# Copies, additions and a weight split reordered around the last attention and output product of a 256-token model

## The edit

The values of tile 1 go to two banks (v1 and v1_rest), each with its own copy, and the second copy is waited for only before the fifth head. The output product of bank out0 starts on the chunks of the first four heads and waits for the others behind them. VectorE scales the rows of tile 0 ahead of the addition of out3, and the warming products ahead of the transposes go from 6 and 4 to 0 and 8. VectorE makes the low part of the first down block (`low_down(2, 0, ...)`) ahead of the additions, no longer in the first step of the MLP, whose first pass is therefore taken out of its loop.

```diff
@@ -73,7 +73,7 @@
     ("sfx0", 3), ("sfx1", 0), ("sfx2", 1), ("sfx3", 2),
     ("z4", 6), ("z5", 7), ("z6", 5), ("z7", 4), ("gl1", 0),
     ("rg0", 1), ("rg1", 2), ("ig0", 3), ("ig1", 0), ("v0", 6),
-    ("sfx4", 7), ("sfx5", 5), ("sfx6", 4), ("sfx7", 7), ("v1", 1),
+    ("sfx4", 7), ("sfx5", 5), ("sfx6", 4), ("sfx7", 7), ("v1", 1), ("v1_rest", 5),
     ("att0", 2), ("att1", 3),
     ("out0", 0), ("out1", 1), ("out2", 6), ("out3", 4),
     ("n2T0", 2), ("n2T1", 3), ("n2T2", 7), ("n2T3", 5),
@@ -714,7 +714,7 @@
             sp.dma_start(w_out[:, 0:4, :], wo[:, 0:4, :]).then_inc(wout_in, 16)
             sp.dma_start(w_out[:, 4:6, :], wo[:, 4:6, :]).then_inc(wout2_in, 16)
 
-            sp.wait_ge(*full("v1", NL))
+            sp.wait_ge(*full("v1_rest", NL))
             sp.dma_start(w_out[:, 6:KD, :], wo[:, 6:KD, :]).then_inc(wout2_in, 16)
 
             def load_up(c, s):
@@ -1224,9 +1224,12 @@
             copy_values(0)
             for h in range(ST_GROUP, ST_H):
                 weight_part(h)
+            act.wait_ge(*full("v1", NL))
+            nc.scalar.copy(st_v[:, 1, 0:256], bank("v1")[:, 0:256]).then_inc(*took("v1"))
             act.wait_ge(lru_m2, 1)
             nc.scalar.activation(lruT, lruT, ACT.Sqrt).then_inc(lru_sq, 1)
-            copy_values(1)
+            act.wait_ge(*full("v1_rest", NL))
+            nc.scalar.copy(st_v[:, 1, 256:512], bank("v1_rest")[:, 0:256]).then_inc(*took("v1_rest"))
             for n in range(2):
                 act.wait_ge(*full(f"att{n}", NL))
                 nc.scalar.copy(XT[:, 2 * n:2 * n + 2, :], bank(f"att{n}")[:, :]).then_inc(*took(f"att{n}"))
@@ -1812,13 +1815,16 @@
                                  ).then_inc(*made(f"ssq{n}"))
 
             def values(t):
-                pe.wait_ge(*free(f"v{t}", l))
                 for u in (8, 9):
+                    job, half = ("v1_rest", 0) if (t, u) == (1, 9) else (f"v{t}", u - 8)
                     unit_ready(u)
-                    ins = product(tile_of(f"v{t}", u - 8), [pair for k in range(KD) for pair in (
+                    if half == 0:
+                        pe.wait_ge(*free(job, l))
+                    ins = product(tile_of(job, half), [pair for k in range(KD) for pair in (
                         (XTH[:, k, token(t)], PH[u % 3][:, k, :]), (XTH[:, k, token(t)], PL[u % 3][:, k, :]),
                         (XTL[:, k, token(t)], PH[u % 3][:, k, :]))])
-                ins.then_inc(*made(f"v{t}"))
+                    if t or u == 9:
+                        ins.then_inc(*made(job))
 
             def z_of(h):
                 job, part = f"z{h}", slice((h % 2) * HD, (h % 2 + 1) * HD)
@@ -1864,9 +1870,11 @@
             for h in range(ST_GROUP, ST_H):
                 suffix_of(h)
             values(1)
-            for t in range(T):
-                pe.wait_ge(*read(f"v{t}", l))
+            pe.wait_ge(*read("v0", l))
+            pe.wait_ge(*read("v1", l))
             for h in range(ST_H):
+                if h == ST_GROUP:
+                    pe.wait_ge(*read("v1_rest", l))
                 job = f"att{h // 4}"
                 if h % 4 == 0:
                     pe.wait_ge(*free(job, l))
@@ -1875,17 +1883,20 @@
                 ins = weighted_values(dst, st_v[:, 0, h * HD:(h + 1) * HD], st_v[:, 1, h * HD:(h + 1) * HD], stW[:, h, :])
                 if h % 4 == 3:
                     ins.then_inc(*made(job))
-            pe.wait_ge(*read("att0", l))
-            pe.wait_ge(*read("att1", l))
             pe.wait_ge(wout_in, (4 * NL + 1) * 16)
             for n in range(4):
                 pe.wait_ge(*free(f"out{n}", l))
-                out_part(n, range(4), True, False)
+                if n == 0:
+                    pe.wait_ge(*read("att0", l))
+                out_part(n, range(2), True, False)
+                if n == 0:
+                    pe.wait_ge(*read("att1", l))
+                out_part(n, range(2, 4), False, False)
             pe.wait_ge(wout2_in, 2 * 16)
             pe.wait_ge(lru_mix, 1)
             for n in range(4):
                 out_part(n, range(4, KD), False, True)
-            transpose_rows("n2T", xn, l, rms_rows, T, "ff0", (6, 4))
+            transpose_rows("n2T", xn, l, rms_rows, T, "ff0", (0, 8))
             keep_warm("ff0", l, 2)
 
             def chunk_up(m, s):
@@ -2269,10 +2280,12 @@
             v.tensor_scalar(big, big, 0.5, None, ALU.mult)
             v.scalar_tensor_tensor(sp_e, lam, -1.0, lam, ALU.mult, ALU.min).then_inc(consts2, 1)
 
-            def scale_rows(n):
+            def scale_rows(n, between=None):
                 for t in range(T):
                     dve.wait_ge(rms_rooted, n * T + t + 1)
                     v.tensor_scalar(xn[:, t, :], X[:, t, :], rss[:, t:t + 1], None, ALU.mult).then_inc(rms_rows, 1)
+                    if between and t == 0:
+                        between()
 
             def low_features(prefix, gain, which):
                 for n in range(4):
@@ -2382,20 +2395,25 @@
             dve.wait_ge(*full("att1", l))
             for s in range(2):
                 low_up(s, w_gate[s], unit(0))
-            add_rows("out")
-            scale_rows(1)
+            low_down(2, 0, unit(0))
+            add_rows("out", range(3))
+            scale_rows(1, lambda: add_rows("out", range(3, 4)))
             low_features("n2T", n2g, 1)
 
-            def chunk_step(mlp, m, s, more_up=True):
+            def chunk_step(mlp, m, s, more_up=True, more_down=True):
                 dve.wait_ge(relu_done, 2 * m + s + 1)
                 v.tensor_tensor(sig[s], sig[s], bank(f"ff{s}")[:, :], ALU.mult).then_inc(*took(f"ff{s}"))
                 dve.wait_ge(*read(f"ff{s}", l, m))
                 split_hidden(mlp, s)
                 if more_up:
                     low_up(s, w_gate[s], unit(m + 1))
-                low_down(2 + s, s, unit(m))
-
-            with dve.Fori(0, N_CHUNK // 2 - 1) as m:
+                if more_down:
+                    low_down(2 + s, s, unit(m))
+
+            mlp = Link(dve, dve_moe)
+            for s in range(2):
+                chunk_step(mlp, 0, s, more_down=s == 1)
+            with dve.Fori(1, N_CHUNK // 2 - 1) as m:
                 mlp = Link(dve, dve_moe, 2 * m)
                 for s in range(2):
                     chunk_step(mlp, m, s)
```

## What the kernel has to compute

```python
def hybrid_mixer(h, w_in, ...):
    q, k, v, xl, gl = jnp.split(h @ w_in, ...)
    ...
    attn = stick_breaking_attention(q, k, v).reshape(B, S, ATTN_WIDTH)
    lru = rg_lru(xl, w_rg, b_rg, w_ig, b_ig, lam) * jax.nn.gelu(gl)
    return jnp.concatenate([attn, lru], axis=-1) @ w_out

def second_block(x, ...):
    h = rms_norm_2(x, norm1_g[l])
    x = x + hybrid_mixer(h, ...)
    h = rms_norm_2(x, norm2_g[l])
    x = x + jnp.square(jax.nn.relu(h @ w_up[l])) @ w_down[l]
    return x
```

## The kernel as it stood

| what | us |
|---|---|
| time, median of 3 runs | 987.83 (985.25 to 988.27) |
| the profiled execution's own time | 985.97 |
| its span | 984.2 |
| TensorE (PE) busy | 952.7 (97%) |
| VectorE (DVE) busy | 545.1 (55%) |
| ScalarE (ACT) busy | 469.6 (48%) |
| share of TensorE in the chain that ended last | 89% |
| granted TensorE clock, mean | 0.992 of full speed |
| copy of the values of tile 1 (ACT L1177) | 0.59, from 761.00 |
| one addition of an output bank (DVE L2380) | 0.69 |

### Profiler output for the unedited kernel

One profiled execution on the slowest core, in us unless ns is written; L12 is line 12 of the kernel. 1 busy time (PEld: TensorE's weight loads), 2 busy tenths in 40 slices (PEclk: granted clock), 3 DMA queues, 4 the chain that ended last, 5 costly groups with the idle time before them and its releaser, 6 DMA issues.

```text
span 984.2 us, 14072 instructions
## 1 busy us (share of the span) xinstructions
PE 952.7 (97%) x5722; PEld 802.8 (82%) x5722; DVE 545.1 (55%) x738; ACT 469.6 (48%) x663; POOL 135.2 (14%) x93
## 2 busy tenths in 40 slices
PE   6999999999999999998899999999999999999998
PEld 6997778777788699877787778877999479999997
DVE  2206757433898441355665348977488345555554
ACT  4345534423687344264263347665486343334331
POOL 4460700000000035438000000000022000000000
PEclk9999998999999999999999999999999999999999
DMA  9832007977796454501198779962403806445521
GB/s 294 295 126 90 1 3 251 343 299 286 286 379 248 134 176 156 215 1 12 44 375 309 256 260 384 389 250 86 140 33 132 296 7 251 171 170 199 204 109 43
DMA packets 96855, 189.46 MB, mean 193 GB/s; under 512 B 8320, under 2 KB 37136, under 8 KB 96672
## 3 DMA queue, kind: packets, MB, share of 16 engines
q1 hardware_dynamic: 95008, 183.97, 51.2%
q0 software_dynamic: 1504, 2.73, 1.2%
q10 hardware_dynamic: 288, 1.98, 0.6%
HBM read 187.62 MB, written 1.05 MB: 192 GB/s over the span
## 4 chain that ended last, share of the span: by engine, by line
PE 89%; ACT 4%; DVE 3%; DMA 2%; issue 1%; SPq 0%; DVEq 0%; ACTq 0%
PE bank L1275 74%; PE bank L1678 2%; PE bank L1708 2%; DMA WE<-in_exp_w_gate_up 1%; PE bank L1377 1%; PE bank L1329 1%; PE bank L1692 1%; DMA WE<-in_w_in 1%; PE bank L1359 1%; ACT XTH L1138 1%; PE bank L1363 1%; DVE X L1937 1%; PE bank L1387 1%; DVE X L1951 1%; ACT WA L894 1%
## 5 line engine op out<-in xcount | busy, mean ns | idle before, releaser
L2120 DVE TENSOR_TENSOR BL<-WE,BH 128x2048 fp32r<-128x2048 f32 x72 | 163.3, 2290 | 39.1 <-ACT BH L935 39.1
L935 ACT CAST BH<-WE 128x2048 fp32r<-128x2048 f32 x72 | 136.5, 1913 | 27.3 <-PE bank L1275 18.1
L766 POOL TENSOR_TENSOR QL<-WE,QH 128x1024 fp32r<-128x1024 f32 (+3 forms) x22 | 55.7, 2549 | 282.5 <-ACT QH L910 231.8
L1275 PE MATMUL bank<-BH,XSA 128*128 128x512 f32 x256 | 82.1, 392 | 0.1
L1275 PE MATMUL bank<-BH,XSB 128*128 128x512 f32 x256 | 81.7, 390 | 0.0
L1275 PE MATMUL bank<-XTH,WL 128*128 128x256 f32 x248 | 70.2, 283 | 0.0
L1275 PE MATMUL bank<-XTL,WH 128*128 128x256 f32 x248 | 70.2, 283 | 0.0
L1275 PE MATMUL bank<-XTH,WH 128*128 128x256 f32 x248 | 70.1, 283 | 0.0
L1074 ACT ACTIVATE XT<-bank 128x256 f32<-128x256 f32 (+1 forms) x40 | 14.6, 364 | 94.0 <-PE bank L1275 79.4
L1275 PE MATMUL bank<-XTH,QH 128*128 128x256 f32 x208 | 59.3, 285 | 0.0
L1275 PE MATMUL bank<-XTH,QL 128*128 128x256 f32 x208 | 58.9, 283 | 0.0
(11 more groups left out here) (389 smaller groups left out, 2461.3 us busy)
## 6 DMA issues: line engine op xcount, KB each, us to landing
WE<-in_exp_w_gate_up SPq DMA_DIRECT2D x64, 1024.0 KB, 9.5
WE<-in_exp_w_down SPq DMA_DIRECT2D x32, 1024.0 KB, 7.8
WE<-in_w_in SPq DMA_DIRECT2D x9, 2048.0 KB, 8.2
WE<-in_w_up SPq DMA_DIRECT2D x16, 1024.0 KB, 5.1
WE<-in_w_down SPq DMA_DIRECT2D x16, 1024.0 KB, 5.9
WE<-in_w_out SPq DMA_DIRECT2D x8, 1024.0 KB, 11.7
WE<-in_w_in SPq DMA_DIRECT2D x6, 1024.0 KB, 8.2
WE<-in_w_in SPq DMA_DIRECT2D x6, 512.0 KB, 8.6
```

What stands on the lines that cost most here:

```text
L766: ins = nc.gpsimd.tensor_tensor(as_raw(QL[u % 3][:, rows, cols], raw), raw, as_raw(QH[u % 3][:, rows, cols].bitcast(F32), raw), ALU.subtract)
L935: nc.scalar.copy(BH[pair_of(b)][:, :], raw[b % N_RAW]).then_inc(blk_high[pair_of(b)], 1)
L1275: ins = nc.tensor.matmul(dst, lhsT, rhs, start=first and n == 0, stop=last and n == len(pairs) - 1)
L2120: v.tensor_tensor(BL[pair_of(b)][:, :], raw[b % N_RAW], BH[pair_of(b)][:, :].bitcast(F32), ALU.subtract).then_inc(blk_low[pair_of(b)], 1)
```

## Timing with the edit

The kernel needs nearly the same time, 0.42% less.

| kernel | us, median (lowest to highest) | runs |
|---|---|---|
| before | 987.83 (985.25 to 988.45) | 7 |
| after | 983.14 (982.75 to 983.37) | 7 |

The ratio is 0.9958, with a 95% interval of 0.9946 to 0.9969: 4.7 us less by the medians, 3.1 to 5.3 us by the interval. The profiled execution took 983.18 us with a span of 981.4 us; before it was 985.97 and 984.2. In this one pair the span fell by 2.8 us.

The account below looks back on a forecast made before the run. TensorE, full from 830 to 970 us, was taken to set the end; 0.72 + 0.72 + 0.4 + 1.3 = 3.1 us off 987.83 gave 984.7, lowered to 984.4 us for a high median. Range: 981.8 to 987.2, 8 times in 10.

Parts of the forecast that it names:

- TensorE sets the end: From 830 to 970 us TensorE is busy throughout, so any wait removed earlier moves the end by as much.
- 0.72 us for the copy of the values: Before the first weighted values: the wait for one copy of 512 columns after the last value product goes, saving 0.72 us.
- 0.72 us for the copy of the second four heads' result: Before the first output product: starting on the first group of heads covers the second group's copy, saving 0.72 us.
- 0.4 us from scaling the first tile ahead of the last addition: After the last output product: transposes start at once, second tile's rows ready 2.89 us after it, saving about 0.4 us.
- 1.3 us from the down block's early low part: Before the first down product: TensorE's 1.26 us idle, waiting for the low part, goes, saving 1.3 us.
- VectorE had room for it among the additions: VectorE was free for most of 779 to 793 us, so the low part's 2.3 us cost nothing there.
- The way to the other side, a late load of the down block: Before the additions: a load some 10 us later would delay additions, norm and transposes, giving about 989 us.
- allowed 0.3 us for that: On the starting time: its median stood near the top of its three times, so 984.7 became 984.4 us.

## Looking back

### Why the time came out as it did, and what of the prediction held

The main cause: the change takes away waits of TensorE at a point behind which hardly anything can absorb a gain. Between there and the MLP's last products the kernel after shows TensorE idle for only 0.9 us in all. All of it lies between the output product's end and the MLP's first up products, where TensorE waits for work that itself waited for TensorE. From the last suffix subtraction to the last addition of the kernel the trace was 3.32 us shorter (225.01 to 221.69). Its parts alone gave 1.52 us (values in two banks and output product by groups of heads), 1.50 us (low part of the first down block made early) and 0.28 us (first tile scaled ahead), together 3.30: they simply add up. The whole change was traced twice, and the stretch took 221.69 and 221.71 us.

- **TensorE sets the end, so a wait taken away moves it by as much.** Right. Between 830 and 970 us TensorE was busy 140.00 of 140.00 us before and after, at a granted clock of 1.00, and each saving ahead of it was still there at the end.
- **0.72 us for the copy of the values, and 0.72 us for the copy of the second four heads' result.** Right, a little small: the two stretches fell by 0.78 and 0.76 us. The copy of the values' second half, of 0.37 us, ended at 761.90, and the fifth head's product began only at about 762.78; the first output product began at 764.23, before the copy of the second four heads (764.34 to 764.93) had even started.
- **0.4 us from scaling the first tile ahead of the last addition.** The direction was right and the size was off: 0.28 us alone, 0.25 in the whole. The transposes of the second tile did begin earlier by the forecast amount, 2.91 us after the last addition's start for 3.28. The forecast had TensorE's own work and the scaled rows ready together. In fact the eight warming products ended at 794.64, 2.67 us after the last output product (791.97). The rows were ready 2.88 us after it, so now the transposes wait for the rows. ScalarE's first read of them then came 0.52 us after their start, where it had been 0.42 with rows that lay ready, and 0.1 us went back. The term was taken from the start of the transposes and not from the first reader behind them.

What that 0.1 us is made of can be read from TensorE's weight loads (PEld): before, then after, then with a ninth warming product.

```profile
796.16 0.97 PEld L1342 LDWEIGHTS bank<-tab,LNB 128*128 128x128 f32 x8
```

```profile
794.90 0.96 PEld L1345 LDWEIGHTS bank<-tab,LNB 128*128 128x128 f32 x8 [0.46 <-DVE LNB L2286]
```

```profile
795.01 0.96 PEld L1345 LDWEIGHTS bank<-tab,LNB 128*128 128x128 f32 x8 [0.24 <-DVE LNB L2286]
```

Before, the rows lay ready, and the first load began 0.11 us ahead of the first transpose (796.27), behind the warming products still running. After, load and transpose begin together (794.90 and 794.91), because the load waits for the rows too, and the eight transposes are recorded with 1.15 us for 1.06. The ninth warming product filled the idle record of 0.27 us, but load and transpose still began together when the rows were there (795.01 and 795.02), and the time to the first up product stayed (4.42 for 4.41 us). So the 0.1 us is the lead of one weight load, which a wait takes away.

- **1.3 us from the down block's early low part.** Right, and the term was too small: 1.50 us alone. These rows show it, TensorE before and then after, the last row of each from the weight loads:

```profile
810.54 0.28 PE L1275 MATMUL bank<-XTH,WL 128*128 128x256 f32 x1
812.08 0.50 PE L1275 MATMUL bank<-WH,HIDH 128*128 128x512 f32 x1 [1.26 <-DVE WL L2018]
812.42 0.40 PE L1275 MATMUL bank<-WL,HIDH 128*128 128x512 f32 x1
812.08 0.19 PEld L1275 LDWEIGHTS bank<-WH,HIDH 128*128 128x128 f32 x1 [1.47 <-DVE WL L2018]
```

```profile
809.28 0.28 PE L1278 MATMUL bank<-XTH,WL 128*128 128x256 f32 x1
809.40 0.40 PE L1278 MATMUL bank<-WH,HIDH 128*128 128x512 f32 x1
809.63 0.40 PE L1278 MATMUL bank<-WL,HIDH 128*128 128x512 f32 x1
809.28 0.19 PEld L1278 LDWEIGHTS bank<-WH,HIDH 128*128 128x128 f32 x1
```

The idle record of 1.26 us is counted from the modelled end of the last up product. Counted by starts, the first down product came 1.54 us after the last up product before, and 0.12 us after it now: 1.42. The missing 0.16 us is the part of that product's recorded 0.28 us that the next one overlaps in a stream. The Trainium skill, page "TensorE: Matmul & The Clock Gate", section "Step-by-step: what each phase is for", says that in a stream the drain of one matmul overlaps the fill of the next and an isolated one can't hide it. The trace agrees that successive products overlap (0.28 us recorded, 0.12 from start to start); as the ends are modelled, it doesn't measure the drain itself. On top of that, the first product after the wait held the next back by 0.34 us where one in the stream holds it 0.23: 0.11 more. Here too its weight load began together with it after the wait (812.08), and 0.12 us ahead of it in the stream (809.28 for 809.40). Together that is 1.53 us for an idle record of 1.26.
- **VectorE had room for it among the additions.** Right. In the whole change the first addition of the output product came 18.36 us after the first output product, 0.89 later than without the early low part, but the second came at its old distance of 20.90 us, so the delay was gone by then.
- **The way to the other side, a late load of the down block.** It did not happen. ScalarE's cast of that block ended at 774.07 us, and VectorE came to it only at 780.38, after its own work on the up blocks, 6.3 us later.

The prediction's sum was 3.1 us, and the traces gave 3.3. The forecast of 984.4 us was 1.3 us too high, mostly because the time it subtracted from, 987.83 us, was high: on the chips of the later runs the kernel before had medians of 986.64 (35 runs) and 986.77 us (11 runs). The prediction had allowed 0.3 us for that. With 3.3 us from 986.7 one comes to 983.4, and the kernel after measured 983.14 and 983.21.

So of the 4.7 us between the first two medians, 3.3 us is the change, and some 1.4 us is not explained by it. A second comparison of the same two kernels gave 3.3 us (2.1 to 4.5), and there the median of the kernel before, not that of the kernel after, had moved. Whether 987.83 was a chance draw or the level of the chip that it was taken on is open: of the 46 later times, seven taken at random reach such a median about 3 times in 100. With VectorE's loop written out and nothing moved the time was 986.76 us (from 1.7 us less to 0.6 us more by the interval), so no part of the layout of the program in it was seen.

Of the variation between executions the eight traces show 0.86 us, all of it ahead of the stretch, which began between 755.22 and 756.08 us. Besides the one wait in the experts they differ there in TensorE's granted clock. The trace that began the stretch first had 0.98 granted in each of the windows 0 to 100, 100 to 200 and 400 to 500 us, and the one that began it last 0.97 in each. The six between don't stand in the order of their clocks, so the clock isn't all of it, and where the rest arises was not seen.

### What to carry to other kernels

Where one engine is full to the end, list its waits ahead of the full stretch and find for each what would end it earlier. Here that was a copy in two halves, a product begun on the half of its input that is ready, and a weight's low part made 29 us earlier, while VectorE was idle. Price such a wait from the last start before it to the start after it, and look one reader further than the instruction that moves. When a saving is a few tenths of a per cent, compare the same stretch in two traces between marks that are the same instruction, since whole executions of one kernel differed here by 4 us, more than the whole change is worth.

### What the runs showed of the hardware

Eight traces agree on the stretch of 222 to 225 us to within 0.02 us where the programs are alike (221.69, 221.71 and 221.70 for the whole change, the last with one more warming product; 225.01 and 225.03 for the kernel before and the one with its loop written out). Yet the program ahead of it, the same in all, with its weight loads from memory and its changes of clock, ended between 755.22 and 756.08 us, and whole executions of the kernel before lay between 985.14 and 989.43.

A TensorE wait with 1.26 us of idle time in the records cost 1.5 us. Behind a wait for VectorE the first weight load began together with its product, not 0.11 to 0.12 us ahead of it as in a stream, and the product's result came 0.1 us later. That was so with 0.27 us of recorded idle time ahead of it, and with none.
